# First network, turns two to four: down units as seven quarter-block products, with the weight sums on GpSimd and VectorE

### What does this kernel compute?

```python
D_MODEL = 1024
SEQ = 512
D_FF = 4 * D_MODEL
...
def first_block(x, c, w_ada, b_ada, ln1, ln2, w_in, conv_w, ssm_conv_w, ssm_conv_b,
...
        u2 = rms_norm(x, ln2[i]) * (1.0 + scale2) + shift2
        hid = jnp.square(jax.nn.relu(u2 @ w_up[i]))
        x = x + gate2 * (hid @ w_down[i])
    return rms_norm(x, final_norm)
```

### What was edited?

In turns two to four each down unit is computed differently. It is a product of a weight matrix (1024 x 256) with the hidden blocks (1024 x 512), and for each of four pairs of feature blocks it is a product of 2 x 2 blocks: weights 2 x 2 of 128 x 128, hidden 2 x 2 of 128 x 256. The new code computes it with seven block products instead of eight, from sums and differences of the blocks, each over four pairs and three fp32r passes, so 84 matmuls of 256 columns instead of 48 of 512. The first weight sum is made by GpSimd in place in the raw weights, the three others by VectorE (`sraw`), which also makes their low part; ScalarE makes the high part. Three differences of the hidden blocks (`hval`, `evals`) are made by VectorE in the up units and split in the same way. Products land in four banks of which three are used for several of the results, so ScalarE copies intermediate sums out (`kept`) between products, and VectorE adds them to the residual. The first turn stays as it was, as do the up units' matmuls.

```diff
+PRODUCTS, A_READ = 7, 5
...
+            def fast_unit(src, ext, n=PAIRS, each=None):
+                s = next_unit()
+                (wh, wl), (rh, rl), (xh, xl) = (unit(whi[s]), unit(wlo[s])), src, ext
+                (sh, dh), (sl, dl) = s_parts(shi[s]), s_parts(slo[s])
+                first, second = HALVES
+                m0, m1 = slice(0, P), slice(P, 2 * P)
+                a, b, c, d = (bank[:, first] for bank in four_banks(s))
+                stationary = {
+                    1: lambda w, e, f, j: w[:, 2 * j, m0], 2: lambda w, e, f, j: w[:, 2 * j, m1],
+                    3: lambda w, e, f, j: w[:, 2 * j + 1, m0], 4: lambda w, e, f, j: e[:, 2 * j, :],
+                    5: lambda w, e, f, j: w[:, 2 * j + 1, m1], 6: lambda w, e, f, j: e[:, 2 * j + 1, :],
+                    7: lambda w, e, f, j: f[:, j, :]}
+                moving = {
+                    1: lambda r, x, j: r[:, 2 * j, first], 2: lambda r, x, j: r[:, 2 * j, second],
+                    3: lambda r, x, j: r[:, 2 * j + 1, first], 4: lambda r, x, j: x[:, j, 0, :],
+                    5: lambda r, x, j: x[:, j, 1, :], 6: lambda r, x, j: r[:, 2 * j + 1, second],
+                    7: lambda r, x, j: x[:, j, 2, :]}
+                into = {1: a, 2: b, 3: c, 4: a, 5: d, 6: b, 7: a}
+                def product(m, pairs=range(n)):
+                    more = m in (4, 6, 7)
+                    if 0 in pairs and not more:
+                        at = {1: 0, 2: 1, 3: 2, 5: 3}[m]
+                        if s:
+                            take_g((2, 3, 0, 1)[at])
+                        else:
+                            take_x(at)
+                    for j in pairs:
+                        w, wlow = stationary[m](wh, sh, dh, j), stationary[m](wl, sl, dl, j)
+                        r, rlow = moving[m](rh, xh, j), moving[m](rl, xl, j)
+                        pe.matmul(into[m], w, r, start=(j == 0 and not more), stop=False, skip_group_check=more)
+                        pe.matmul(into[m], w, rlow, start=False, stop=False, skip_group_check=more)
+                        last = pe.matmul(into[m], wlow, r, start=False, stop=(j == n - 1), skip_group_check=more)
+                    if n - 1 in pairs:
+                        last.then_inc(tile_done, 1)
+                if each is not None:
+                    pe.wait_ge(act_ready, each.now(4 * (n - 1) + 1))
+                    product(1)
+                    pe.wait_ge(act_ready, each.now(4 * (n - 1) + 2))
+                    product(2)
+                    product(3, range(n - 1))
+                    product(5, range(n - 1))
+                    pe.wait_ge(act_ready, each.now(4 * (n - 1) + 3))
+                    product(3, range(n - 1, n))
+                    pe.wait_ge(act_ready, each.now(4 * n))
+                    product(5, range(n - 1, n))
+                else:
+                    product(1)
+                    product(2)
+                    product(3)
+                t["sl"].add()
+                pe.wait_ge(s_low, t["sl"].now())
+                pe.wait_ge(copied, t["cp"].now(1))
+                product(4)
+                if each is None:
+                    product(5)
+                pe.wait_ge(copied, t["cp"].now(2))
+                product(6)
+                pe.wait_ge(copied, t["cp"].now(3))
+                product(7)
+                t["cp"].add(4)
...
+            with turns(pe, 3, t, {"n": 8, "g0": 4, "g1": 4, "g2": 4, "g3": 4, "x0": 2, "x1": 2, "x2": 2, "x3": 2,
+                                  "op": 4 * PAIRS, "sl": 4, "cp": 16}):
+                for u in range(4):
+                    fm_unit(ahi, alo)
+                for u in range(4):
+                    fast_unit((hhi, hlo), (ehi, elo), each=t["op"] if u == 0 else None)
...
+            def fast_highs(more=0):
+                s = slot[0]
+                slot[0] ^= 1
+                t[f"land{s}"].add(16)
+                t["sr"].add()
+                act.wait_ge(sums_ready, t["sr"].now())
+                act.wait_ge(tile_done, t["tile"].now(more))
+                act.activation(whi[s][:], raw[s][:], ACT.Copy).then_inc(hi_split, 1)
+            def keep(dst, bank, gain):
...
+            def up_unit(u, s):
+                if u in (1, 2):
+                    split_unit()
+                if u == 3:
+                    fast_highs()
+                gated(gs[:, 0, :], s, 0, ACT.Relu)
+                high_b1(u)
+                high_t1(u)
+                if u == 3:
+                    act.activation(shi[s ^ 1][:], sraw[:], ACT.Copy).then_inc(s_high, 1)
+                gated(gs[:, 1, :], s, 1, ACT.Relu)
+                high_b2(u)
+                if u < 3:
+                    high_tx(u)
+            def down_unit(u, s, gain, last=False):
+                (a, b, c, d), (first, second) = four_banks(s), HALVES
+                g0, g1 = gain(2 * u), gain(2 * u + 1)
+                k0, k1 = kept[:, 0, :], kept[:, 1, :]
+                def done(count):
+                    act.wait_ge(tile_done, t["tile"].now(count))
+                if u in (1, 2):
+                    act.wait_ge(sums_ready, t["sr"].now())
+                    act.wait_ge(tile_done, t["tile"].now())
+                    act.activation(shi[s ^ 1][:], sraw[:], ACT.Copy).then_inc(s_high, 1)
+                if last and u:
+                    for k in (2 * u - 2, 2 * u - 1):
+                        stream(ahi, gf, k, True)
+                act.wait_ge(kept_used, t["ku"].now())
+                done(1)
+                keep(k0[:, first], a, g0)
+                if u == 0:
+                    high_tx(3)
+                done(2)
+                keep(k1[:, second], b, g1)
+                if u == 0:
+                    fast_highs()
+                    act.wait_ge(tile_done, t["tile"].now())
+                    act.activation(shi[s ^ 1][:], sraw[:], ACT.Copy).then_inc(s_high, 1)
+                done(5 if u == 0 else 4)
+                keep(k0[:, second], a, g0)
+                done(5)
+                keep(k1[:, first], d, g1)
+                t["ku"].add()
+                if u in (0, 1):
+                    fast_highs(A_READ)
+                elif u == 2 or not last:
+                    s2 = slot[0]
+                    slot[0] ^= 1
+                    t[f"land{s2}"].add(16)
+                    act.wait_ge(landed[s2], t[f"land{s2}"].now())
+                    act.wait_ge(tile_done, t["tile"].now(A_READ))
+                    act.activation(whi[s2][:], raw[s2][:], ACT.Copy).then_inc(hi_split, 1)
+                t["tile"].add(PRODUCTS)
+                if last and u == 3:
                     for k in (2 * u, 2 * u + 1):
-                        if last:
-                            stream(ahi, gf, k, True)
-
-            ffn_turn(True)
-            with turns(act, 2, t, {"land0": 64, "land1": 64, "tile": 16, "val": 8}):
-                ffn_turn()
+                        stream(ahi, gf, k, True)
+            def fast_turn(last=False):
...
+            def first_sum(s, more):
+                pool.wait_ge(landed[s], t[f"land{s}"].now(more))
+                w = unit(raw[s])
+                pool.tensor_tensor(even(w)[:, :, P:2 * P], even(w)[:, :, P:2 * P], odd(w)[:, :, P:2 * P], ALU.add)\
+                    .then_inc(s1_ready, 1)
...
+            def other_sums(s):
+                w, (e, f) = unit_view(raw[s]), s_parts(sraw)
+                t["s1"].add()
+                dve.wait_ge(s1_ready, t["s1"].now())
+                dve.wait_ge(s_low, t["sl"].now())
+                link(tt(even(e), even(w)[:, :, P:2 * P], even(w)[:, :, 0:P], ALU.subtract))
+                tt(odd(e), odd(w)[:, :, 0:P], even(e), ALU.subtract)
+                tt(f, odd(w)[:, :, P:2 * P], even(e), ALU.subtract).then_inc(sums_ready, 1)
+            def sums_low(s):
+                t["sl"].add()
+                dve.wait_ge(s_high, t["sl"].now())
+                tt(slo[s][:], sraw[:], r32(shi[s][:]), ALU.subtract).then_inc(s_low, 1)
+            def part_low(dst, src, hi):
+                t["fh"].add()
+                t["op"].add()
+                dve.wait_ge(f_high, t["fh"].now())
+                tt(dst, src, r32(hi), ALU.subtract).then_inc(act_ready, 1)
+            def first_tile(u, s):
+                first, second = HALVES
+                gate_used(s, 0)
+                tt(sq[:, 0, :], gs[:, 0, :], gs[:, 0, :], ALU.mult).then_inc(v0_ready, 1)
+                dve.wait_ge(v0_ready, t["v"].now(1))
+                t["t"].add()
+                tt(hval[:, 2 * u, second], sq[:, 0, second], sq[:, 0, first], ALU.subtract).then_inc(t_ready, 1)
+                part_low(hlo[:, 2 * u, first], sq[:, 0, first], hhi[:, 2 * u, first])
+            def second_tile(u, s):
+                first, second = HALVES
+                gate_used(s, 1)
+                t["v"].add()
+                tt(sq[:, 1, :], gs[:, 1, :], gs[:, 1, :], ALU.mult).then_inc(v1_ready, 1)
+                dve.wait_ge(v1_ready, t["v"].now())
```

(187 more changed lines are left out.)

5 lines of the change are left out of this document (added).

### What did one profiled run look like?

The page is one execution under the profiler, slowest core; times in us unless marked ns, Lnnn a source line. Parts: engine busy times, 40 slices in busy tenths (PEclk is TensorE's granted clock), DMA queues, the critical chain, the costliest instruction groups (busy, mean ns, idle before and its releaser), DMA issues.

```text
span 2227.4 us, 28763 instructions
## 1 busy us (share of the span) xinstructions
PE 2194.7 (99%) x10988; PEld 1835.4 (82%) x10988; DVE 1297.0 (58%) x1831; ACT 858.5 (39%) x1223; POOL 25.3 (1%) x24
## 2 busy tenths in 40 slices
PE   7999999999999999999999999999999999999998
PEld 5888888888888898888888888889878778888887
DVE  5677777777673475434475344354777746434344
ACT  5655555543222342322342222234455444222224
POOL 0000000000000000000000000000001000000000
PEclk9999999999999999999999999999999999999999
DMA  7423223225543334223223322323121002232321
GB/s 254 134 83 105 96 95 108 98 76 161 179 151 106 102 118 129 95 95 101 93 90 103 105 94 95 95 95 93 48 70 39 20 31 83 95 98 98 108 85 67
DMA packets 208141, 222.10 MB, mean 100 GB/s; under 512 B 9413, under 2 KB 200330, under 8 KB 205994
## 3 DMA queue, kind: packets, MB, share of 16 engines
q1 hardware_dynamic: 206362, 210.26, 29.2%
q10 hardware_dynamic: 1680, 10.49, 1.2%
HBM read 218.57 MB, written 2.16 MB: 99 GB/s over the span
## 4 chain that ended last, share of the span: by engine, by line
PE 93%; DVE 3%; DMA 1%; issue 1%; ACT 1%; ACTq 0%; DVEq 0%; SPq 0%
PE G L561 25%; PE G L563 25%; PE G L562 25%; PE G L612 2%; PE G L613 2%; PE G L614 2%; PE X L779 1%; PE G L1066 1%; DMA araw<-in_w_ada 1%; PE X L1085 1%; PE G L575 1%; PE G L577 1%; PE G L576 1%; PE X L1049 1%; PE X L1075 1%
## 5 line engine op out<-in xcount | busy, mean ns | idle before, releaser
L561 PE MATMUL G<-ahi,whi 128*128 128x512 f32 x1472 | 584.1, 397 | 0.0
L563 PE MATMUL G<-ahi,wlo 128*128 128x512 f32 x1472 | 574.2, 390 | 0.0
L562 PE MATMUL G<-alo,whi 128*128 128x512 f32 x1472 | 573.7, 390 | 0.0
L1894 DVE TENSOR_TENSOR wlo<-raw,whi 128x2048 fp32r<-128x2048 f32 (+3 forms) x172 | 386.9, 2249 | 239.5 <-ACT whi L1226 236.5
L1226 ACT ACTIVATE whi<-raw 128x2048 fp32r<-128x2048 f32 (+3 forms) x176 | 330.1, 1875 | 442.8 <-PE G L563 423.4
L562 PEld LDWEIGHTS G<-alo,whi 128*128 128x128 f32 x1472 | 277.2, 188 | 58.0 <-issue 1.9
L563 PEld LDWEIGHTS G<-ahi,wlo 128*128 128x128 f32 x1472 | 276.7, 188 | 58.5
L561 PEld LDWEIGHTS G<-ahi,whi 128*128 128x128 f32 x1472 | 277.2, 188 | 57.7 <-issue 2.1
L561 PE MATMUL G<-hhi,whi 128*128 128x512 f32 x784 | 305.8, 390 | 0.5 <-issue 0.5
L563 PE MATMUL G<-hhi,wlo 128*128 128x512 f32 x784 | 305.0, 389 | 0.0
L562 PE MATMUL G<-hlo,whi 128*128 128x512 f32 x784 | 305.0, 389 | 0.0
(11 more groups left out here) (430 smaller groups left out, 2873.1 us busy)
## 6 DMA issues: line engine op xcount, KB each, us to landing
raw<-in_w_in SPq DMA_DIRECT2D x43, 1024.0 KB, 5.1
raw<-in_w_up SPq DMA_DIRECT2D x38, 1024.0 KB, 5.3
raw<-in_w_down SPq DMA_DIRECT2D x32, 1024.0 KB, 5.1
raw<-in_w_gate SPq DMA_DIRECT2D x22, 1024.0 KB, 5.1
braw<-in_w_ada SPq DMA_DIRECT2D x12, 1024.0 KB, 5.3
raw<-in_w_in SPq DMA_DIRECT2D x20, 512.0 KB, 4.4
araw<-in_w_ada ACTq DMA_DIRECT2D x8, 1024.0 KB, 18.1
bc<-acum_dram SPq DMA_DIRECT2D x8, 1024.0 KB, 7.0
```

The costliest lines, as they stand in the source:

```text
L561: pe.matmul(bank[:], wh[:, j, f], rh[:, j, :], start=(j == 0), stop=False)
L562: pe.matmul(bank[:], wh[:, j, f], rl[:, j, :], start=False, stop=False)
L563: last = pe.matmul(bank[:], wl[:, j, f], rh[:, j, :], start=False, stop=(j == k - 1))
L1894: tt(wlo[s][:, 0:n], raw[s][:, 0:n], r32(whi[s][:, 0:n]), ALU.subtract).then_inc(lo_split, 1)
```

### What were the times without the change?

| | us |
|---|---|
| median of 3 runs | 2228.59 (2226.56 to 2232.87) |
| profiled execution, its span | 2227.4 |
| TensorE matmul busy | 2194.7 (99%) |
| VectorE busy | 1297.0 (58%) |
| ScalarE busy | 858.5 (39%) |
| GpSimd busy | 25.3 (1%) |
| chain of waits, share on TensorE | 93% |

### What happened to the run time?

The edit cost 1.8% of the run time.

| | before | after |
|---|---|---|
| median, us | 2227.74 (4 runs) | 2266.56 (2264.96 to 2271.25, 4 runs) |
| profiled execution, span, us | 2227.4 | 2263.2 |
| TensorE matmul busy, us | 2194.7 | 2195.2 |
| VectorE busy, us | 1297.0 | 1396.9 |
| ScalarE busy, us | 858.5 | 906.6 |

The ratio is 1.0177 (95% interval 1.016 to 1.0194): the change makes the kernel 38.8 us slower.

A forecast was written before the change was run, and what follows sets the result against it. TensorE was taken to bound the kernel where the change acts. Terms of 2 + 17 - 3 + 4 minus about 2 us made 18 us of loss, giving 2246 us, range 2229 to 2260.

The forecast's parts named there:

- Half products save 0.79 us a unit: Each down unit: 84 half products take 10.1 us against 10.9 for 48 full ones, 9.4 us saved in twelve units.
- The wait at product 2: At each change from up to down, TensorE stalls about 3 us for a difference delayed about 1.3 us by VectorE's sums.
- The late release of the kept buffer: Second down unit: the buffer released late stalls TensorE about 1.4 us more.
- Turns two and three lose 1 us each net: Turns two and three: the stalls of about 3 and 1.4 us outweigh the saving by about 1 us each.
- The forecast's 9.4 us of VectorE's work a down unit: VectorE in each down unit: weight low 2.29, three sums 2.1, their low 1.75, draining banks about 3.2 us.
- The last turn's waits of 4 to 6 us in three down units, and 3 us where the second network starts: Last turn: ScalarE's streams precede product 4's copies and VectorE's load exceeds 13 us a unit; about 17 us of stall.
- The 2 us that the sum took off for overlapping vector starts: In the sum of all terms: about 2 us deducted because vector starts overlap.
- GpSimd off the path: Down units: GpSimd's weight sum is off the path; no time was given for it.
- The rival by which most of the 9.4 us would stay: Elementwise work overlaps better and streams run ahead, so nearly all the saving stays: 2220 us; faster was given 0.10.

### Why was the prediction wrong?

The forecast was slower, 2246 us in a range of 2229 to 2260; the kernel took 2266.6 us against 2227.7. The direction and the three places of the loss (the change from up to down, the last turn's copies, the start of the second network) were right, its size was half. What failed are two terms: the wait at the change from up to down, put at half of what it measured, and TensorE's work at the lower clock behind each long wait, about 10 us, which stood in no term.

**Main cause.** TensorE stood idle for 34 us in the three down phases (the four down units of a turn), where it never waited before, because VectorE and ScalarE, which wait for each other, were late with what the seven products ask for. In the down phase of turn two VectorE was busy for 38.2 us, against 15.7 before, in a phase that TensorE alone would do in 40.3. By the traces, the loss is made up as follows (us):

| | turn two | turn three | turn four |
|---|---|---|---|
| products saved | -3.2 | -3.2 | -3.2 |
| TensorE idle | 6.7 | 6.2 | 21.0 |
| half products at 0.213 instead of 0.12 us | 2.1 | 1.9 | 6.3 |
| rest, around the restarts | 0.5 | 0.7 | 1.5 |
| down phase, after less before | 6.1 | 5.6 | 25.6 |

With the 3.4 us by which the second network's first unit is longer, that is 40.7 us. The experiments divide the 39 us between the medians. About 14 us come from one order: in the last turn ScalarE made the second network's input ahead of the copies for which TensorE waited. With that work moved behind the copies alone the kernel took 2252.7 us, and the last down phase fell from 69.1 to 53.4 us. Most of the rest is the work of VectorE's sums with the waits that hang on them. With three orders changed (this one, the second up tile ahead of the sums, the kept buffer released sooner) it was still 2251.8 us; with VectorE's three weight sums taken out of that kernel, about 2.1 us a unit, it was 2234.6 us. How these 17 us divide between VectorE's busy time and the waiting of the two engines for each other is not shown, and other orders and a second kept buffer (the tile into which ScalarE copies the banks) were not run. At 2234.6 us the kernel is still 7 us above the one before. Its trace shows 9.3 us of waits (3.4, 2.7 and 2.6 us at product 2), some 4 us of half clock, 1 us around the restarts and a longer first unit of the second network (10.2 against 6.8 us), less the 9.6 us that the products save.

**Half products save 0.79 us a unit.** Right: they were issued every 0.12 us wherever TensorE ran undisturbed at the full clock, 40.3 us for a phase of four units against 43.5. But no down phase of the changed kernel showed that saving.

**The wait at product 2, forecast as 3 us a turn.** This is the wait of a turn's first down unit ahead of the second of its seven products. It was mis-sized: the waits were 6.5, 6.0 and 5.7 us. The forecast had VectorE do the sums ahead of the second tile with a delay of 1.3 us. In the trace VectorE squared that tile 4.3 us after it could: it had idled 1.41 us for ScalarE's high part of the sums, made their low part and three more sums, and one of these took 1.63 instead of 0.69 us beside GpSimd's. Its consequence was misjudged too. With the tile put first the waits fell to 3.4, 2.9 and 3.2 us, and the kernel still took 2265.3 us, because part of the wait moved to later products and more of the work ran at the lower clock.

**The late release of the kept buffer, forecast as 1.4 us a turn in the second down unit.** It did not come: in turns two and three TensorE did not wait in the second down unit, and 0.2 us in the third. With the second tile put first, and the wait at product 2 shorter, it came up, as 1.1 and 2.1 us.

**Turns two and three lose 1 us each net.** This is the step that failed there: their down phases were 6.1 and 5.6 us longer than before. The forecast sum of a turn was -3.2 + 3 + 1.4; the trace has -3.2 + 6.5 + 0.2 in turn two, and 2.1 us of half clock and 0.5 us around the restarts that stood in no term. The forecast's 9.4 us of VectorE's work a down unit is borne out by the trace (38.2 us in four). What it left too small is what that work does at the change from up to down, when three of a turn's four sets of sums (from 932.4, 946.9 and 957.5 us in turn two) and the second up tile lie in the phase, each high part on ScalarE waits for sums on VectorE, and each low part on VectorE for the high part.

**The last turn's waits of 4 to 6 us in three down units, and 3 us where the second network starts.** Right: 6.0, 4.9 and 4.4 us, and 3.4 us. The order behind them was read rightly. The 2 us that the sum took off for overlapping vector starts had no row behind them, and nothing in the traces gives them.

**What the sum left out.** TensorE's granted clock fell to half, 1.2 GHz, in each of the six waits of 4.4 to 6.5 us or just behind it, and 24.3 us of the work that followed ran at a half product every 0.213 us, which is 10 to 11 us more than at 0.12. No such stretch was in the rows before, where TensorE never waited in these turns. The Trainium skill, "TensorE: Matmul & The Clock Gate", Part 1, has the clock at either 1.2 or 2.4 GHz by how busy the array was; the trace agrees, with windows at 0.50 and at 1.00. Not all of this is to be had back: with the three waits at product 2 filled by matmuls of no use, the clock stayed at 1.00 in turns two and three and behind the first wait of turn four, and the kernel took 2263.6 us, 3 us less, with intervals that overlap. The three down phases were 5 us shorter in sum, of which 1.3 us come from an earlier start of product 2.

**GpSimd off the path.** Wrong by 6 us. GpSimd's own sum of about 1.6 us was never waited for, but with it left out the kernel took 2260.8 us and the waits at product 2 fell to 4.4, 4.4 and 4.3 us, since VectorE's operations beside it took their usual time.

Taken together, the forecast sum of 18 us lacked about 10 us in turns two and three, and about 11 us in turn four and the start behind it, where the half clock and the longer wait at product 2 come on top of the waits that it had; the 2 us taken off are the rest. The rival by which most of the 9.4 us would stay, since the elementwise work overlaps, was refuted: in no turn did it.

### What carries over to other kernels?

A cut in TensorE's work that is paid for in elementwise work needs a budget of the engine that pays, phase by phase: here VectorE reached 9.6 us in a unit of 10.1, handovers in its chain with ScalarE became waits of TensorE, and halving the longest of these waits by order gained about 1 us. Put work that nothing waits for yet (here the next network's input) behind the copies that release TensorE: that alone was worth 14 of 39 us. Where a wait of several microseconds is forecast on a TensorE that was busy throughout, add the work that runs at the lower clock behind it, and take it as an upper bound when another engine is behind (here 5.5 us by the rate of issue, 3 us in the kernel's time).

### What did the runs show of the hardware?

- After waits of 4.4 to 6.5 us on a TensorE that had been busy throughout, the granted clock was 0.50 for 3.4 to 4.7 us of the work that followed. Shorter waits did it too: after waits of 2.6 to 3.6 us in the kernels with changed orders up to 6.1 us of work ran at 0.50, and only one such wait, of 2.7 us, had none behind it. So a wait cut from 6.5 to 3.4 us did not bring the clock back. A matmul of 256 columns was then issued every 0.213 us, 1.78 times the 0.12 us at 1.00, not twice.
- A VectorE operation with both inputs in SBUF that starts while GpSimd adds two SBUF tensors takes longer: 1.63 against 0.69 us for 128 x 512, and 3.17 against 2.29 us for 128 x 2048, beside an addition on GpSimd of 1.3 to 2.1 us. One that was already running when GpSimd's started kept its time (0.69 us for the sum ahead of each of the three of 1.63 us). With GpSimd's additions out, all twelve sums of the former kind had a mean of 0.69 us. The Trainium skill, "GPSIMD Engine Reference", section 1, says that GpSimd's SBUF interfaces are shared with VectorE, with contention for instructions that have two SBUF inputs. The traces agree, with 0.9 to 1.1 us in eleven of the twelve additions and 0.2 us in one.
